# A decoder block on eight cores: other units for the weight-converting loads, and another last unit for every second pair's projections

## What was changed

The first hunk concerns the slots to which a pair's projections are dealt. For pairs 2, 4 and 6 the last slot with a share of its own is now unit 16p-7 and not 16p-2; in the units from there to 16p-1 the limit stands at the pair's full cost. The second hunk replaces the units of the 24 converting loads: before, one in every fourth unit from 18 to 110; after, one in each of 18, 20, 22, 24, every second unit from 40 to 56 and from 72 to 88, and 104 and 107.

```diff
     for p in range(1, NP):
-        slots = list(range(16 * (p - 1) + 4 if p > 1 else 13, 16 * p - 1))
+        slots = list(range(16 * (p - 1) + 4 if p > 1 else 13, 16 * p - (1 if p % 2 else 6)))
         els = [el for job in proj_jobs(p) for el in pieces_of(job)]
         cost, w = sum(elem_cost(el) for el in els), sum(weight[s] for s in slots)
         done = 0.0
         for s in slots:
             done += weight[s]
             proj_lim[s] = (p - 1 + done / w) * cost
-        proj_lim[16 * p - 1] = p * cost
+        for s in range(slots[-1], 16 * p):
+            proj_lim[s] = p * cost
...
-CASTS = {}
-for _k in range(24):
-    CASTS.setdefault(18 + 4 * _k, []).append(_k)
+CAST_UNITS = [18, 20, 22, 24] + list(range(40, 58, 2)) + list(range(72, 90, 2)) + [104, 107]
+CASTS = {u: [k] for k, u in enumerate(CAST_UNITS)}
```

## The program it belongs to

```python
u = rms_norm(h, pre_mix_g)                      # h: 16 meta tokens, then x; 2064 x 1024
p = u @ w_in                                    # GLU input, q, k, v (16 heads of 64), two gates
y_conv = conformer_conv(p_glu, dw_w, dw_b, conv_ln_g, conv_ln_b, w_conv_out)  # width 31, layer norm, silu
# stick-breaking attention, query blocks of 128, keys s < t only
z  = q @ k.T / 8
sp = where(mask, softplus(z), 0)
a  = exp(where(mask, z - reverse_cumsum(sp), -inf))
y_attn = (a @ v) @ w_attn_out
h = h + rms_norm((g_conv * y_conv + g_attn * y_attn) @ w_o, post_mix_g)
u = rms_norm(h, pre_ffn_g)
a, b = split(u @ w_ffn_in)                      # D_FF = 2816
h = h + rms_norm((silu(a) * b) @ w_ffn_out, post_ffn_g)
```

## Where the time went without the edit

| what | us |
|---|---|
| median of 3 runs | 1900.23 |
| fastest run | 1898.58 |
| the profiled execution, its own time | 1908.22 |
| its span, slowest core (core 2) | 1906.6 |
| spans of the 8 cores | 1858.2 to 1906.6 |
| busy: PE / DVE / ACT / POOL | 1487.4 / 1248.1 / 739.8 / 255.1 |

### One profiled run, no edit

How to read it: one execution, slowest core, us unless ns; L and a number is a source line. 1 busy time by engine, 2 the same in 40 slices (tenths; PEclk the granted TensorE clock), 3 DMA queues, 4 the chain that set the end, 5 groups by cost and what they waited for, 6 DMA issues and landing times.

```text
span 1906.6 us, 29099 instructions; the slowest of 8 cores (1858.2 to 1906.6 us)
## 1 busy us (share of the span) xinstructions
PE 1487.4 (78%) x10336; PEld 706.9 (37%) x10472; DVE 1248.1 (65%) x913; ACT 739.8 (39%) x1189; POOL 255.1 (13%) x355
## 2 busy tenths in 40 slices
PE   3669896988896875446648858566889999999998
PEld 2325453343453442223323423222334444444443
DVE  2899996899996877668849869993523223242212
ACT  4644352454452457687635424311122122131110
POOL 3211001001001114433300100001111000010000
PEclk9779997999998997679769969777999999999999
DMA  6497989757959899776997977988697353443231
GB/s 165 97 127 100 140 140 133 112 103 117 163 103 113 132 172 149 133 153 129 135 153 169 154 143 171 214 210 221 200 248 235 104 205 133 151 160 120 99 111 45
DMA packets 480189, 279.50 MB, mean 147 GB/s; under 512 B 408736, under 2 KB 441632, under 8 KB 471600
## 3 DMA queue, kind: packets, MB, share of 16 engines
q1 hardware_dynamic: 343712, 187.96, 45.0%
q0 software_dynamic: 100112, 59.25, 22.5%
q10 hardware_dynamic: 36224, 30.42, 6.3%
HBM read 194.20 MB, written 55.57 MB: 131 GB/s over the span
## 4 chain that ended last, share of the span: by engine, by line
PE 54%; DMA 15%; DVE 9%; issue 9%; ACT 7%; SPq 3%; POOL 2%; ACTq 1%; DVEq 0%; POOLq 0%
PE pp L1570 14%; PE pp L1618 8%; PE pp L1635 8%; PE pp L1622 7%; PE pp L1509 6%; DMA aT<-aw 5%; DVE om L1285 4%; SPq L873 3%; PE pp L1445 3%; DVE aw L1294 3%; DMA ycs<-ycs_d 3%; PE pp L1465 2%; PE pp L1494 2%; DMA ycs_d<-yst 2%; DMA wsl<-wffin_bf 2%
## 5 line engine op out<-in xcount | busy, mean ns | idle before, releaser
L1285 DVE TENSOR_TENSOR_SCAN om<-om,ones 128x144 f32<-128x144 f32 (+15 forms) x256 | 618.4, 2446 | 72.5 <-ACT om L1080 72.3
L1080 ACT ACTIVATE om<-pp 128x832 f32<-128x832 f32 (+12 forms) x352 | 294.1, 840 | 485.8 <-PE pp L1445 276.0
L1294 DVE TENSOR_TENSOR aw<-om 128x144 bf16<-128x144 f32 (+15 forms) x256 | 321.5, 1297 | 35.6 <-DMA aT<-aw 35.4
L1396 DVE TENSOR_TENSOR hT<-pp,sl 128x512 bf16<-128x512 f32 x88 | 60.2, 690 | 230.9 <-PE pp L1622 203.9
L1618 PE MATMUL pp<-u2T,wsl 128*128 128x512 bf16 x687 | 166.1, 382 | 17.8 <-DMA wsl<-wffin_bf 6.5
L1570 PE MATMUL pp<-uT,wq 128*128 128x512 bf16 (+1 forms) x550 | 134.8, 382 | 44.6 <-ACT uT L1089 14.6
L1622 PE MATMUL pp<-u2T,wsl 128*128 128x512 bf16 x690 | 165.2, 380 | 0.7
L1465 PE MATMUL pp<-aT,vp 128*64 128x256 bf16 (+1 forms) x1280 | 90.8, 296 | 93.0 <-DMA aT<-aw 92.6
L1635 PE MATMUL pp<-wfo,hT 128*128 128x512 bf16 x690 | 151.9, 379 | 4.9 <-DVE hT L1396 4.2
L1249 ACT ACTIVATE sl<-pp 128x512 f32<-128x512 f32 x88 | 52.4, 597 | 260.6 <-PE pp L1618 260.6
L1570 PE MATMUL pp<-uT,wsl 128*128 128x512 bf16 (+1 forms) x617 | 132.2, 355 | 15.4 <-ACT ys L1146 5.6
(11 more groups left out here) (110 smaller groups left out, 1667.1 us busy)
## 6 DMA issues: line engine op xcount, KB each, us to landing
wsl<-wffin_bf SPq DMA_DIRECT2D x44, 1024.0 KB, 5.1
gtL<-gt_d SPq DMA_DIRECT2D x32, 512.0 KB, 5.2
wsl<-wo_bf SPq DMA_DIRECT2D x12, 1024.0 KB, 5.6
wffin_bf<-w_ffn_in POOLq DMA_DIRECT2D x22, 512.0 KB, 15.6
xt<-x SPq DMA_DIRECT2D x16, 512.0 KB, 6.9
y_d<-ys ACTq DMA_DIRECT2D x32, 256.0 KB, 5.2
yg<-y_d POOLq DMA_DIRECT2D x16, 512.0 KB, 5.6
gt_d<-sgt ACTq DMA_DIRECT2D x32, 256.0 KB, 3.8
```

The costliest lines, as they stand in the source:

```text
L1080: e.activation(out=om[s][:, :, b + off:b + off + w], in_=ppv(n % 2)[:, :, 0:w], func=AF.Sigmoid, scale=-0.125).then_inc(om_done, 1)
L1285: e.tensor_tensor_scan(out=keys, data0=keys, data1=ones1[:, 0:1].to_broadcast([128, n]), initial=1.0, op0=ALU.mult, op1=ALU.mult).then_inc ...
L1294: e.tensor_tensor(out=aw[u % 3][:, h, b:E], in0=om[u % 3][:, h, b + 1:E + 1], in1=om[u % 3][:, h, b:E], op=ALU.subtract).then_inc(mu_done, 1)
L1396: e.tensor_tensor(out=hT[:, hc, :], in0=bank(2 * fi + 1)[:, :], in1=sl[fi][:], op=ALU.mult).then_inc(f_dve, 1)
```

## Measured

The kernel now needs 1.3% less time.

The kernel after took 1871.03 us (median of 4 runs, 1867.46 to 1875.86), the kernel before 1899.4 us (median of 4 runs): 28.4 us less. Some executions of every kernel are some per cent slower, whatever it is (one of before's four took 2056.49 us): the medians count them, while the ratios, and the means over the cores further down, leave them out. The ratio of the two kernels' times is 0.9865 with a 95% interval of 0.9835 to 0.9895: faster, by less than 2%. The profiled execution spans 1874.3 us on its slowest core (core 1) and 1848.1 to 1874.3 us over the eight; busy times are those of before within 8 us (PE 1495.1, DVE 1247.3, ACT 739.9 us; the trace of before lacks 136 of 10,472 matmuls), so what went is waiting.

What follows compares the result with a forecast made beforehand. VectorE's scans bound large tiles; in small-tile stretches engines wait for transposes sharing DMA with converting loads and weight slices. Gains of 14 and 7 us less 5 us net 16 us: 1,884 us, 8 times in 10 between 1,864 and 1,906 us.

Steps and rivals of the forecast that it cites:

- three stretches of small attention tiles: Around 325, 585 and 950 us; VectorE idle there for 18.8, 9.0 and 26.7 us of each 50 us.
- the largest term: Stretch at 950 us: half of TensorE's 27.7 us wait for transposes comes back, 14 us.
- What ends the waits in the worst of them is the transpose: Small tiles around 950 us: transpose aw to aT kept TensorE waiting 27.7 us and VectorE 17.5 us in 60 us.
- The change takes the converting loads out of these stretches: Small tiles: the same 24 converting loads go to every second unit with a large tile, where VectorE bounds.
- Half of 27.7 us comes back at 950 us, 14 us: Worst small-tile stretch: half of TensorE's wait for the transpose aw to aT is won, 14 us.
- The two milder stretches, 7 us: Small tiles around 325 and 585 us, VectorE idle for 27.8 us together: a quarter is won, 7 us.
- 5 us lost to denser loads between 700 and 900 us: Between 700 and 900 us denser converting loads meet the layer norm's loads and stores: 5 us taken off the gain.
- Pulls the release of the weight slices ahead of the smallest units: Pairs 2, 4 and 6: projections ending earlier move the slices' loads ahead of the smallest units; no separate size given.
- The strongest rival: GpSimd's bursts: nine loads beside the layer norm delay its loads and large units' transposes, costing 25 us against 16: 1,909 us.

## Looking back

### Why the prediction held in direction and range and missed in its terms

The prediction said 1,884 us, between 1,864 and 1,906 us, a gain of 16 us from converting loads leaving three stretches of small attention tiles. Measured were 1871.03 us: inside the range, the gain 28.4 us. The mechanism was wrong in its main point, and that the time lay in the range is in part luck: the largest term gave 0.2 us, and 10.0 us came from a place for which the sum had no term. A converting load is one of GpSimd's 24 loads that turn float32 weights into bf16; times by units are means of the eight cores in one profiled execution of each kernel.

The main cause of the measured gain is where GpSimd's loads really leave: one load that no longer stands ahead of an urgent block, and the light bursts ahead of the smallest units. First, one converting load among large tiles: before, the load listed at unit 110 left at 1079.8 us, in the middle of seven weight slices and 13 us ahead of the block `ycs` of the convolution's output product. That block took 23.1 us to land, and TensorE waited 15.6 us at once for it. With only the last two converting loads at 104 and 107 instead of 106 and 110, the block landed after 8.7 us, the kernel was faster by 0.5% (0.9952, 0.992 to 0.9984), and units 108 to 111 by 8.7 us of the change's 10.0 us. That is over a third of the 1.35% measured. The prediction had no such term; its view went to small tiles alone.

Second, around the boundaries at units 32 and 64 the change won 9.7 us, and there both of its parts are needed (3.7 and 6.0 us; the loads' new units alone won 1.7 us and lost 0.1 us there, the earlier end alone lost 1.5 and 0.3 us). With the projections' earlier end alone the kernel did not gain (1.0016, 0.9986 to 1.0046); with the loads' new units alone it won 0.9% (0.9906, 0.9868 to 0.9944); with both 1.35% (0.9865, 0.9835 to 0.9895). The two last intervals overlap, so what the earlier end adds is not settled by them. The mean of the eight cores over all these runs is steadier: 17.0 us less than before with the new units alone, 9.0 us more with the earlier end alone, and some 24 us less with both, so the two act together. Two other runs bear it out: with both parts in place but three and four converting loads in the bursts behind the projections' end, nothing was left of the gain on the slowest core (0.9998, 0.9969 to 1.0028) and 3.9 us in the mean of the cores; with both in place but GpSimd's loads held until the last sigmoid of the smallest unit, the ratio was 0.9957 (0.9913 to 1.0000), and hardly any time moved across these two boundaries any more.

Step by step:

- "What ends the waits in the worst of them is the transpose": true as a reading of the trace, but no measure of what can be won. TensorE's waits for transposes fell from 92.6 to 56.2 us and VectorE's from 35.4 to 8.6 us over the whole kernel, and a transpose between 940 and 1000 us landed in 4.0 us, not 10.4 us. Yet with the loads' new units alone TensorE waited 81.6 us for transposes in the mean of the cores, against 81.9 us before, and the kernel gained 0.9%; with the earlier end alone it waited 66.8 us, and the kernel gained nothing. The Trainium skill, "DMA: Bandwidth & Descriptors", section "Issuing engines are not separate DMA queues", says that transfers of all issuing engines run on the same 16 DMA engines and interleave; the traces agree: in that stretch SyncE's transposes landed in 10.4 us beside three converting loads and three slices from GpSimd, in 9.1 us beside the slices without converting loads, in 6.8 us beside three converting loads without the slices, and in 4.0 us beside one converting load (one execution each). So the slices weighed at least as much as the loads that the prediction meant.
- "The change takes the converting loads out of these stretches": failed. GpSimd works its list in order and stands at a wait for TensorE most of the time, so a load leaves when the wait ahead of it ends and not at its listed unit. The load listed at unit 40 (355.8 us) left at 290.2 us, among the small tiles. Around the first boundary three such loads left before (one at 287.8 us, two at 311.2 us) and one in the kernel after; around the second it was two and one, not none.
- "Half of 27.7 us comes back at 950 us, 14 us": the step that failed by most. Units 88 to 103 took 8.2 us more and 8.4 us less, 0.2 us in sum. With the loads' new units alone they won 3.6 us; the earlier end, which by itself cost 9.8 us there, took that away, although no converting load left there between 882 and 990 us. So a light burst was not enough for it to pay at this boundary, and why is open. The shorter waits for transposes in that window (27.7 to 7.1 us on TensorE) did not shorten the units by as much.
- "The two milder stretches, 7 us": they gave 9.7 us, near the forecast, but with the loads' new units alone it was 1.6 us. So the size came out by another way than by loads that leave, which is luck.
- "5 us lost to denser loads between 700 and 900 us": near. Units 68 to 87 took 2.8 us more in the kernel after and 4.2 us more with the new units alone, of one execution each.
- "Pulls the release of the weight slices ahead of the smallest units": right, 278.6 us in place of 308.6 us, and no term was given to it, though alone it cost 9.0 us in the mean of the cores. The strongest rival named bursts of GpSimd as a danger beside the layer norm; they were real, but decisive at the first two pair boundaries.

What stays open: the time after unit 112, where the two kernels have the same lists, differs by 0 to 5.6 us between the profiled executions, for which no cause was found; the times by units are means over the cores and account for 21.8 us, not for all of the 28.4 us on the slowest core; and the groups of units come from one execution of each kernel, so differences of 1 or 2 us in them carry nothing. By how much each of the slices of projections and convolution matters in a burst was not tried apart.

### What to carry to other kernels

When one engine issues loads in program order and waits for others in between, the listed place of a load says little of when it leaves; read its real issue time from the timeline, and count what leaves with it after each wait. Keep bulky transfers that nobody needs soon out of the stretch between a wait and the loads that are needed next, whatever the size of the tiles there. Compare units of work and not windows of time, and do not take a sum of waits for the time to be won. Test two scheduling changes together and apart: here one costs time alone and adds to the gain of the other.

### What was not expected of the hardware

GpSimd's loads landed one behind the other, and the delay outlasted the bulky one: with a 512 KB converting load among 256 KB slices, that load took 13.6 us to land, the last slice, issued 12 us behind it, 21.2 us (6.8 us without it) and the 1 MB block 23.1 us (8.7 us).

The landing time of one converting load depended strongly on its company, and not on its own kind alone: 16.7 us as the median of all 22 in the kernel after; in the 60 us from 940 us on, 28.6 us with three of them and three slices of the projections (kernel before), 15.0 us with three and no such slices (earlier end alone), 42.8 us with four right behind the slices.

Concentrating all 24 such loads among the smallest tiles cost no more in total than spreading them (ratio 1.0002): units 28 to 31 and 96 to 103 lost 14.8 us, and 14.3 us came back in units 108 to 111 and behind them, of which 8.7 us at the place where a single load had cost as much.
